# Expert visits of 64+32 slots, in fewer PSUM banks, with a seventh weight buffer

### Which function is being tuned?

```python
h = adaln(x, norm2_g, mod[:, 3], mod[:, 4])          # (256, 2048)
probs = softmax(h @ router_w)                        # 16 experts in 4 groups
# one group per token, the best 2 of its 4 experts, gates normalised
for each expert e:                                   # D = 2048, D_FF = 1024
    hid = silu(xb @ w_gate[e]) * (xb @ w_up[e])      # xb: the tokens that chose e
    y   = hid @ w_down[e]                            # weighted by the token's gate
x = x + mod[:, 5] * sum_of_y
out = rmsnorm(x, final_g)
```

### What was edited?

A visit now has 96 slots. The first 64 are computed as before, two products side by side in halves of the array. Slots 64 to 95, for an expert with more than 64 tokens, are computed by four products of 32 columns side by side. The two halves of the columns of gate, and of up, share one bank; down takes two banks and one more for the 32 slots; its products and those of `combine` are 512 elements wide where they were 256. The one-hot gather is 96 wide. An expert with more than 96 tokens now sets off the loop behind the first, which has `NOVER` = 5 visits. Two 1024-wide copies per visit (a duplicate of the first 64 columns of xg) are gone. The weights go through seven buffers; the first two chunks take buffers that the mixer frees early. TensorE awaits each chunk by itself, where it awaited gate and up together. In a visit of over 64 tokens both buffers of a gate/up step are released at the end of the step.

```diff
 NSLOT = 6
 NSLOT_B = 4
+ESLOT = 7
 XH = 64
-NOVER = 4
+XT = 32
+CAP = XH + XT
+NOVER = 5
...
-        FILLS = [transfers(NITEMS - 1, s) for s in range(NSLOT)]
+        def expert_fills(m):
+
+            return m // ESLOT + 1
+
+        TRUNK_FILLS = [transfers(NITEMS - 1, s) for s in (4, 5, 0, 1, 2, 3)] + [0]
+        MAIN_FILLS = [TRUNK_FILLS[s] + len(range(s, 12 * NE, ESLOT)) for s in range(ESLOT)]
...
-            def expert_chunk(j, start, sem=None, count=None):
-
-
-                if sem is not None:
+            def expert_chunk(m, start):
+
+                j, s = m % 12, m % ESLOT
...
+            for m in range(12 * NE):
+                if m == 0:
                     sp.wait_ge(ev("N_scaled0"), 1)
                     sp.wait_ge(ev("N_scaled1"), 1)
                     sp.wait_ge(ev("N_scaled2"), 1)
                     sp.wait_ge(ev("N_scaled3"), 1)
-                expert_chunk(j, 0)
-            for m in range(12 * NE - NSLOT):
-                v, j = divmod(m + NSLOT, 12)
-                expert_chunk(j, expert_at(v) * EXPERT, main["slot_used"], m + 1)
+                elif 2 <= m < 6:
+                    sp.wait_ge(*used(ITEMS[last_in(m - 2, NITEMS)]))
+                elif m == 6:
+                    sp.wait_ge(ev("x1_ready"), 4)
+                elif m >= ESLOT:
+                    sp.wait_ge(main["slot_used"], m - ESLOT + 1)
+                expert_chunk(m, expert_at(m // 12) * EXPERT)
...
                 for kk in range(8):
-                    ins = nc.scalar.activation(x[:, 8 + kk, 0:P], src[:, kk, :], ACT.Identity,
+                    ins = nc.scalar.activation(x[:, 8 + kk, :], src[:, kk, 0:CAP], ACT.Identity,
                                                scale=a2[:, 8 + kk:9 + kk], bias=sh2[:, 8 + kk:9 + kk])
-                ins.then_inc(L["xg_act_scaled"], 1)
-                act.wait_ge(L["xg_act_scaled"], e + 1)
-                nc.scalar.activation(x[:, 8:16, P:192], x[:, 8:16, 0:XH], ACT.Copy).then_inc(L["xg_act"], 1)
+                ins.then_inc(L["xg_act"], 1)
 
...
-                        o = bank(gathered_at(e, kt // 8), 2)[:, kt % 8 * P:(kt % 8 + 1) * P]
+                        o = bank(gathered_at(e, kt // 8), 2)[:, kt % 8 * P:kt % 8 * P + CAP]
                         ins = mm(o, x1[:, t, kt * P:(kt + 1) * P],
                                  pos1h[:, t, :], start=(t == 0), stop=(t == NT - 1))
                     if kt % 8 == 7:
...
-            def combine(L, e, q, b, many_e):
-
+            def combine(L, e, p, b, many_e):
 
                 def products(full):
                     for t in range(NT):
                         for h in range(2):
-                            rows = slice(0, P) if full else slice(XH * h, XH * h + XH)
-                            c0 = q * 512 + 256 * h
-                            ins = mm(bank(b + h)[:, t * 256:(t + 1) * 256], pgT[e % 2][rows, 2 * h + t, :],
-                                     y_sb[rows, c0:c0 + 256], start=True, stop=True)
+                            rows = slice(XH * h, XH * h + XH)
+                            ins = mm(bank(b + 2 * h + t), pgT[e % 2][rows, t, :], y_sb[rows, 512 * p:512 * p + 512],
+                                     start=True, stop=not full)
+                    if full:
+                        for t in range(NT):
+                            for h in range(2):
+                                c4 = p + 2 * h
+                                rows = slice(XT * c4, XT * c4 + XT)
+                                ins = mm(bank(b + 2 * h + t), pgT[e % 2][rows, 2 + t, :], y_x[rows, :],
+                                         start=False, stop=True)
                     ins.then_inc(L["combined"], 1)
 
                 with pe.If(many_e > 0):
@@ -967,49 +992,55 @@
...
             def expert(L, e, n, fills, many_before, many_e):
 
                 def chunk(j):
-                    pe.wait_ge(slot_full[j % NSLOT], 16 * (fills[j % NSLOT] + 2 * e + j // NSLOT + 1))
-                    return at((j % NSLOT) * SLOT, SLOT)
+                    m = 12 * e + j
+                    pe.wait_ge(eslot_full[m % ESLOT], 16 * (fills[m % ESLOT] + expert_fills(m)))
+                    return at(eslot[m % ESLOT], SLOT)
 
                 def gate_up(q):
 
-                    ws = [chunk(2 * q + m).rearrange("p (k n) -> p k n", n=FF) for m in range(2)]
-
-                    def products(full):
-                        for m in range(2):
+                    ws = []
+
+                    def products(m, full):
+                        for kk in range(4):
+                            kt = 4 * q + kk
+                            for hf in range(2):
+                                ins = mm(bank(own(e) + m)[XH * hf:XH * hf + XH, :], xg[e % 2][:, kt, 0:XH],
+                                         ws[m][:, kk, hf * 512:(hf + 1) * 512], start=(kt == 0), stop=(kt == KT - 1))
+                        if not full:
+                            ins.then_inc(L["slot_used"], 1)
+                        elif m == 1:
                             for kk in range(4):
                                 kt = 4 * q + kk
-                                for hf in range(2):
-                                    if full:
-                                        o, x0 = bank(own(e) + 2 * m + hf), xg[e % 2][:, kt, XH * hf:XH * hf + P]
-                                    else:
-                                        o = bank(own(e) + 2 * m + hf)[XH * hf:XH * hf + XH, :]
-                                        x0 = xg[e % 2][:, kt, 0:XH]
-                                    ins = mm(o, x0, ws[m][:, kk, hf * 512:(hf + 1) * 512],
+                                for c4 in range(4):
+                                    last = ins
+                                    ins = mm(bank(own(e) + 2)[XT * c4:XT * c4 + XT, :], xg[e % 2][:, kt, XH:CAP],
+                                             ws[c4 // 2][:, kk, (c4 % 2) * 512:(c4 % 2 + 1) * 512],
                                              start=(kt == 0), stop=(kt == KT - 1))
+                            last.then_inc(L["slot_used"], 1)
                             ins.then_inc(L["slot_used"], 1)
 
-                    with pe.If(many_e > 0):
-                        products(True)
-                    with pe.Else():
-                        products(False)
+                    for m in range(2):
+                        ws.append(chunk(2 * q + m).rearrange("p (k n) -> p k n", n=FF))
+                        with pe.If(many_e > 0):
+                            products(m, True)
+                        with pe.Else():
+                            products(m, False)
 
                 def down(c):
 
                     w = chunk(8 + c).rearrange("p (k n) -> p k n", n=D)
 
                     def products(full):
-                        for n4 in range(4):
-                            for f in (2 * c, 2 * c + 1):
+                        for f in (2 * c, 2 * c + 1):
+                            for q in range(2):
                                 for h in range(2):
-                                    cs, wc = slice(256 * h, 256 * h + 256), w[:, f % 2, n4 * 512 + 256 * h:n4 * 512 + 256 * h + 256]
-                                    if full:
-
-                                        ins = mm(bank(own(e) + n4)[:, cs], hidT[:, f, XH * h:XH * h + P], wc,
-                                                 start=(f == 0 and h == 0), stop=(f == 7 and h == 1),
-                                                 skip_group_check=True)
-                                    else:
-                                        ins = mm(bank(own(e) + n4)[XH * h:XH * h + XH, cs], hidT[:, f, 0:XH], wc,
-                                                 start=(f == 0), stop=(f == 7))
+                                    c0 = 512 * (2 * h + q)
+                                    ins = mm(bank(own(e) + 1 + q)[XH * h:XH * h + XH, :], hidT[:, f, 0:XH],
+                                             w[:, f % 2, c0:c0 + 512], start=(f == 0), stop=(f == 7))
+                            if full:
+                                for c4 in range(4):
+                                    ins = mm(bank(own(e) + 3)[XT * c4:XT * c4 + XT, :], hidT[:, f, XH:CAP],
+                                             w[:, f % 2, 512 * c4:512 * c4 + 512], start=(f == 0), stop=(f == 7))
                         ins.then_inc(L["slot_used"], 1)
 
                     with pe.If(many_e > 0):
@@ -1023,16 +1054,12 @@
                     pe.wait_ge(L["xg_act"], e + 1)
                 gate_up(0)
                 if e > 0:
-                    pe.wait_ge(L["y_ready"], 4 * e - 2)
+                    pe.wait_ge(L["y_ready"], 3 * e)
                     combine(L, e - 1, 0, b, many_before)
-                    pe.wait_ge(L["y_ready"], 4 * e)
-                    combine(L, e - 1, 1, b + 2, many_before)
                 gate_up(1)
                 if e > 0:
-                    pe.wait_ge(L["added"], 4 * e - 3)
```

(137 more changed lines are left out.)

58 lines of the change are left out of this document (34 added, 24 removed).

### What did one profiled run look like?

One profiled execution on the slowest core, in us unless ns is written; L12 is line 12 of the kernel. 1 busy time (PEld: TensorE's weight loads), 2 busy tenths in 40 slices (PEclk: granted clock), 3 DMA queues, 4 the chain that ended last, 5 costly groups with the idle time before them and its releaser, 6 DMA issues.

```text
span 1625.6 us, 18101 instructions
## 1 busy us (share of the span) xinstructions
PE 1501.9 (92%) x8030; PEld 925.6 (57%) x8030; DVE 590.8 (36%) x778; ACT 187.8 (12%) x332; POOL 13.9 (1%) x21
## 2 busy tenths in 40 slices
PE   4889999999999999989889989989999999999995
PEld 3667887888445546535435535536484554557533
DVE  5776467876852232122122122122112222111213
ACT  3000332111101211101101101101010110101102
POOL 2000000000000000000000000000000000000000
PEclk9899999999999999999999999999999999999998
DMA  9999686988785599999999999999869999986993
GB/s 335 351 361 388 237 318 244 359 323 349 308 334 186 200 372 409 415 414 410 415 412 410 411 413 404 414 412 405 326 245 395 388 414 414 409 307 259 395 413 143
DMA packets 156608, 573.62 MB, mean 353 GB/s; under 512 B 9782, under 2 KB 44746, under 8 KB 135370
## 3 DMA queue, kind: packets, MB, share of 16 engines
q1 hardware_dynamic: 150952, 566.33, 89.3%
q10 hardware_dynamic: 5540, 5.50, 1.1%
HBM read 569.71 MB, written 2.10 MB: 352 GB/s over the span
## 4 chain that ended last, share of the span: by engine, by line
PE 59%; DMA 23%; SPq 7%; DVE 7%; ACT 2%; issue 1%; DVEq 0%; ACTq 0%
PE ps L987 23%; DMA mem<-in_moe_w_up 21%; PE ps L1011 8%; PE ps L705 7%; PE ps L913 6%; SPq L316 5%; PE ps L936 5%; PE ps L1007 3%; DVE mem L1126 3%; PE ps L958 2%; DVE mem L1108 1%; SPq L322 1%; DMA mem<-in_w_in 1%; DMA mem<-in_w_mod 1%; DVE mem L1160 1%
## 5 line engine op out<-in xcount | busy, mean ns | idle before, releaser
L987 PE MATMUL ps<-mem 128*64 128x512 f32 (+1 forms) x2048 | 523.3, 611 | 49.3 <-DMA mem<-in_moe_w_up 48.9
L987 PEld LDWEIGHTS ps<-mem 128*64 128x64 f32 (+1 forms) x2048 | 179.8, 147 | 359.2 <-issue 353.9
L1108 DVE TENSOR_TENSOR mem<-mem,ps 128x1024 f32<-128x1024 f32 x84 | 98.8, 1205 | 395.1 <-PE ps L958 218.2
L1108 DVE TENSOR_TENSOR mem<-ps,mem 128x512 f32<-128x512 f32 (+6 forms) x105 | 71.1, 717 | 362.6 <-PE ps L1011 205.4
L1011 PE MATMUL ps<-mem 128*64 128x256 f32 x1792 | 198.1, 382 | 1.6 <-issue 1.6
L705 PE MATMUL ps<-mem 128*128 128x256 f32 x896 | 196.5, 380 | 1.8 <-ACT mem L477 1.1
L705 PEld LDWEIGHTS ps<-mem 128*128 128x128 f32 x896 | 169.4, 190 | 26.1 <-ACT mem L477 1.3
L1011 PEld LDWEIGHTS ps<-mem 128*64 128x64 f32 x1792 | 127.9, 138 | 67.4 <-issue 3.5
L1126 DVE SCALAR_TENSOR_TENSOR mem<-mem 128x4096 f32<-128x4096 f32 x32 | 143.4, 4482 | 20.3 <-DMA mem<-in_w_mod 19.4
L936 PEld LDWEIGHTS ps<-mem 128*128 128x128 f32 x1024 | 118.5, 194 | 14.5 <-issue 14.5
L936 PE MATMUL ps<-mem 128*128 128x128 f32 x1024 | 122.4, 279 | 2.9 <-DVE mem L1442 2.9
(11 more groups left out here) (240 smaller groups left out, 685.3 us busy)
## 6 DMA issues: line engine op xcount, KB each, us to landing
mem<-in_moe_w_gate SPq DMA_DIRECT2D x64, 2048.0 KB, 17.3
mem<-in_moe_w_up SPq DMA_DIRECT2D x64, 2048.0 KB, 18.9
mem<-in_moe_w_down SPq DMA_DIRECT2D x64, 2048.0 KB, 20.9
mem<-in_w_mod SPq DMA_DIRECT2D x32, 2048.0 KB, 9.1
mem<-in_w_mod SPq DMA_DIRECT2D x32, 1024.0 KB, 12.7
mem<-in_w_in SPq DMA_DIRECT2D x14, 2048.0 KB, 13.6
mem<-in_w_out SPq DMA_DIRECT2D x8, 2048.0 KB, 13.4
mem<-in_w_in SPq DMA_DIRECT2D x8, 1536.0 KB, 11.4
```

What stands on the lines that cost most here:

```text
L987: ins = mm(o, x0, ws[m][:, kk, hf * 512:(hf + 1) * 512], start=(kt == 0), stop=(kt == KT - 1))
L1108: return V.tensor_tensor(o, a, b, op)
```

### What were the times without the change?

| | before |
|---|---|
| median of 3 runs | 1621.4 us (1617.98 to 1625.32) |
| the profiled execution | 1627.35 us, span 1625.6 us |
| TensorE busy | 1501.9 us, 92% |
| VectorE, ScalarE busy | 36%, 12% |
| expert weights | 3 x 64 transfers of 2 MB |
| DMA, whole span | 573.62 MB, 353 GB/s |

### What was predicted before the run?

The prediction took weight transfers to bound most visits of the expert loop and TensorE the two wide ones. Its sum was 1621.4 - 48 (wide visits) - 5 (seventh buffer) - 1.5 (start) = 1567 us, range 1550 to 1588.

### What happened to the run time?

New time over old: 0.969, so faster.

The changed kernel takes 1570.3 us (median of 4 runs, 1568.9 to 1575.2) where the kernel before takes 1622.4 us on the same chip: a ratio of 0.969, 95% interval 0.966 to 0.971, or 52 us less. The profiled execution took 1575.2 us, with a span of 1573.5 us.

The account below looks back on a forecast made before the run.

Parts of the forecast that it names:

- What bounds the loop: Expert loop: most visits wait for weights, 61.65 us apart; visits of over 64 tokens wait for TensorE, one lasting 95.5 us.
- cheaper down brings a narrow visit only more waiting: Narrow visits of the expert loop: a cheaper down product only lengthens the wait for weights; no gain was counted.
- The 48 us of the wide visits: Two wide visits of the expert loop: they cost about 48 us, and nearly all of it comes back.
- nothing regains what a wide visit loses: Expert loop before the change: the about 48 us that two wide visits cost are not regained by other visits.
- The wide visit at 74.5 us: Wide visit: gate/up 4 x 10.5 and down 20.7 us, 21 less; the lag of 13 fits seven buffers' 36 us.
- The added waits hide behind the weights: Expert loop: the added waits and products hide behind the weight transfers; no cost was put in the sum.
- single waits might bring some us by a tighter pace: Expert loop: single waits and the seventh buffer could tighten the pace of 61.65 us, for some us outside the sum.
- 5 us for the seventh buffer: Start of the expert loop: the seventh buffer is filled before it, one chunk less to wait for, 5 us.
- 1 to 2 us at the start from smaller gathers and dropped copies: Start: smaller gathers and dropped copies give 1 to 2 us, counted as 1.5 in the sum.
- The slower side: Behind the expert loop: an expert with over 96 tokens sets off five more visits, about 1897 us; chance 9%.

### Why was the prediction right in its sum, and wrong in single steps?

The prediction was 1567 us (range 1550 to 1588), and the time is 1570.3. The sum came out, by terms that missed both ways. Below, the loop is the time from the first gate/up product to the end of the last down; visits count from 0, and 9 and 13 are the wide ones, to experts with more than 64 tokens.

**The main cause.** The two wide visits had been the loss, and what won most of it back is that TensorE now spends 78 us in such a visit instead of 95.5. With the work of these visits made up to 96 us again, and nothing else changed, the kernel took 1607.1 us instead of 1570.3, and its loop 34.4 us more of the 55.9 us that the change had saved. Next came the seventh buffer (8.3 us of loop when it alone was taken away, 9.1 with long wide visits) and the single waits for gate and up (6.8 us when they alone were undone, 10.2 with the other two undone). Undone one upon another they make 34.4 + 9.1 + 10.2 = 53.7 of the 55.9 us; all three undone gave the time of the kernel before (ratio 1.001, 0.999 to 1.003). The last 2.2 us are not assigned, and single executions scatter by as much: 512-wide products, the early first chunks, the dropped copies and the late release of the buffers in a wide visit all lie in it.

**Where the time went.** Predicted were 48 us from the wide visits, 5 from the seventh buffer and 1.5 at the start, 54.5 in all. Measured, in the two profiled executions: visits 9 to 15 shrank by 45.2 us (479.7 to 434.5), visits 0 to 8 by 10.7, the start gave nothing (the loop began 1.7 us later), and the tail cost 2.1 us. That is 52.1.

**What bounds the loop.** The prediction said that the narrow visits wait for weights and the wide ones for TensorE. That held but for the visits right behind a wide one, which wait for little or nothing. In the changed kernel visits 3 to 8 start 61.8 us apart ((1116.0 - 744.9) / 6), as in the kernel before ((1125.0 - 753.5) / 6 = 61.9). The prediction added that cheaper down brings a narrow visit only more waiting. Down did not even get cheaper: half as many instructions, each of twice the columns, took 13.88 us where they took 13.96.

**The 48 us of the wide visits would nearly all come back.** They did: with the extra slots left out of every product, so that no visit is wide, the loop took 962.6 us, only 4.9 us less than the changed kernel's 967.5 (1.4 in visits 9 to 12, and 3.6 in visits 13 to 15). But the prediction gave these 48 us to the shorter visit, with the buffers to take up its lag, and the shorter visit is worth 34.4 with seven buffers and 35.2 with six. The reason is a ledger that it had only half drawn up. It took it that nothing regains what a wide visit loses, and in the kernel before 17 us of 67 were regained already: two visits 33.6 us over the pace cost 50.2 us, by the 429.5 us that visits 9 to 15 of the changed kernel take when none is wide.

The excess of a wide visit over the pace of the weights is paid back by the visits behind it, each as far as TensorE's own work in it is shorter than the time that its weights take. That work is 58.4 us in the first (it still adds up the wide visit), 54.5 in the others, and 49.2 in the last, which gathers nothing; the weights take 61.8 us, and 59.4 in the last (measured without wide visits, its down at a granted clock of 0.89). Behind visit 9 that is 3.4 + 7.3 + 7.3 = 18.0 us, behind visit 13 it is 3.4 + 10.2 = 13.6 us. The excesses of the changed kernel, 17.8 and 17.1 us with the waits at the start of the visits, leave nothing and 3.5 us; measured are 1.4 and 3.6. Those of visits of 96 us, 34.5 and 33.7, leave 16.5 and 20.1 us; measured are 17.1 and 20.2, and no buffer can change that. What buffers can change is the rest. Visits 9 to 12 took 263.7 us with long wide visits, seven buffers and single waits, 267.6 with six buffers, 271.5 with gate and up awaited together as well, and 272.6 in the kernel before. That further loss is buffers that stood full while TensorE lagged: the DMA stopped (a share of 0.73 in the wide visit of the kernel before), and visits 11 and 12 had to wait for weights again. Seven buffers and single waits took it away. With the short wide visit of the changed kernel six buffers lost only 2.9 us of it, so the lag hardly needed the seventh.

**The wide visit at 74.5 us.** It measured 78 (79.6 and 78.9 with the wait for its first chunks). Gate/up steps are as estimated (7.02 + 3.57 against 10.5), down is 22.9 us and not 20.7. In gate/up the 32-column products of a step come in one block; in down they alternate with the 64-column ones, row block by row block. Eight narrow down instructions take 1.87 us there and 13.88 / 8 = 1.74 in a narrow visit; eight of the 32-column ones take 1.00 us there and 3.57 / 4 = 0.89 in the gate/up block. That is 0.11 to 0.13 us at each of the 16 changes of width. The Trainium skill, page "TensorEngine Tiling (Array Packing)", section "Tiling Modes", says that changing the tiling mode drains TensorE; by that rule each change costs something, and the trace agrees.

**The added waits hide behind the weights; single waits might bring some us by a tighter pace.** This is the step that missed. The sum gave single waits no term, and they are worth 7 to 10 us of loop. The pace is not tighter: with gate and up awaited together visits 3 to 8 start 62.0 us apart, against 61.8. What moves is the start of a wide visit: it begins with its first landed chunk instead of its second, about 5 us earlier, and from the start of the second wide visit to the end TensorE alone sets the time, so the end moves too. Another 1.4 to 1.7 us of it is the last down, which ran at a granted clock of 0.91 or 0.89 with gate and up awaited together and at 1.00 with single waits; whether the waits did that is not shown. Of the 10.2 us, measured with six buffers and long wide visits, 3.9 arise in visits 9 to 12.

**5 us for the seventh buffer** was right for what it named, the chunk that is there at the start (5.0 us in visits 1 and 2), and left out another 3 to 4 us, the waits of visit 12.

**1 to 2 us at the start from smaller gathers and dropped copies.** Not seen. The first gather, 96 wide, took 10.44 us instead of 8.98, with a granted clock of 0.70 instead of 0.85 in the 11 us around it, so more of it ran at 1.2 instead of 2.4 GHz. The same gather took 9.24 to 10.61 us in the six kernels of the experiments; whether narrower products had a part in the clock was not tried. At full clock a gather of 64 instructions takes 5.53 + 1.96 = 7.49 us, against 5.56 + 1.79 = 7.35 before: a quarter less of moving columns bought nothing. At the pace of this kernel's products of 256 columns (196.5 us for 896 of them) 96 columns would take 82 ns and 128 columns 110 ns; an instruction took 115 ns with 96 (5.53 us for 48) and 116 with 128, so at 96 something else than the moving columns sets the time. The Trainium skill, page "TensorE: Matmul & The Clock Gate", section "LDWEIGHTS (loading the stationary operand)", gives a weight load a time that goes with its columns, by an estimate from its formula about 107 ns for 128 of them; the 115 ns at 96 moving columns are near that.

**A cost that was not in the sum** is the tail: 23.0 us behind the last down instead of 20.9. The chain of the kernel before:

```profile
1604.71 3.62 DVE mem L1108 x5
1608.33 0.02 issue
1608.35 0.73 ACT mem L607 x2
```

and of the kernel after, where the first `combine` waits for all of y and then covers two quarters of the columns:

```profile
1550.49 1.90 DVE mem L1135 x3
1552.39 0.54 issue
1552.93 2.01 PE ps L976 x8
1554.94 0.02 issue
1554.96 1.23 DVE mem L1135
1556.20 0.02 issue
1556.22 0.73 ACT mem L621 x2
```

The squares begin 5.7 us behind the last down, where they began 3.6 us behind it. So the near hit of the whole is in part luck and rests on misses that cancel: the wide visits, the start and the tail gave less than said, the visits before the first wide one 5.7 us more, by the single waits.

**The slower side**, an expert with over 96 tokens, did not come about: the page of the kernel after lists 3 x 64 weight transfers, so no second loop ran.

### What carries over to other kernels?

When most stages of a stream wait for memory and a few for an engine, keep a ledger: the excess of a slow stage against what the stages behind it can pay back before the next slow one or the end. Work taken out of a slow stage pays in full as long as the excess is over that sum, and next to nothing below it (here two visits cut from 96 to 78 us brought 34.4 us, and leaving out their extra work altogether only 4.9 more); buffers only see to it that nothing beyond the ledger is lost. And look at what the slow stretch waits for at its start, since a delay there moves everything up to the next wait for memory.

### What did the runs show of the hardware?

Products of 128x32 on four column groups ran at 3.57 us for 32 instructions of 512 columns, half the 7.02 us that 32 instructions of 128x64 on two groups took: four did run at once. Changing between the two within a stream cost 0.11 to 0.13 us each time. A gather of 96 moving columns ran no faster than one of 128 (7.49 against 7.35 us). Down as 64 instructions of 512 columns took 13.88 us, and as 128 instructions of 256 columns 13.96.
